# Hybrid RWKV-7 and sparse-attention block: in the turned slots of the middle stage, the level work goes ahead of the pieces

## The chip, the cores and the metric

One Trainium2 chip runs the same program on 8 cores. Each core computes the rows of its own 128 positions of the output, and repeats for itself the part of the sequence that these need. The cores exchange nothing. The metric is the device time of the slowest core in microseconds (us), as the median over runs.

## The reference, cut to what matters

The input is one sequence of 1024 rows of 1024 numbers. One block does this:

```
h = rms_norm(x);  z = h @ w_in                      # one wide projection
y = concat(RWKV7(z_a), sparse_attention(z_b)) @ w_out
x = x + rms_norm(y)
x = x + rms_norm(square(relu(rms_norm(x) @ w1)) @ w2)
x = x + rms_norm((p @ w_ple) * sigmoid(rms_norm(x) @ w_gate))

# RWKV7: 8 heads, a 64x64 state each, step by step over 1024 positions
sa    = state @ (-kk)
state = state * w + outer(sa, kk * a) + outer(v, k)
o     = state @ r
```

Sparse attention scores all keys for each query, keeps the best 256 and takes a softmax over these; it also has 8 heads of 64.

## The kernel before, in words

The kernel has three stages. `project` makes the projections and the index scores. `mix_heads`, the middle stage, runs the RWKV-7 recurrence and the sparse attention. `from_mix_on` does the output projection, the feed-forward part and the gate.

The middle stage treats the 8 RWKV heads as two halves (h = 0 and 1) of 4 heads each. The sequence is cut into 8 tiles of 128 positions, and a tile into two chunks of 64. Inside a chunk the recurrence is written with the inverse of a triangular 64x64 matrix. The inverses of its 16x16 diagonal blocks are there beforehand; two **levels** join them to blocks of 32 and then of 64. A level is a product on TensorE (`product_of`, L1150), a copy of it on ScalarE (`level_copies`, L1422), a sum on TensorE (`sum_of` L1160 and, at level 0 only, also `turned_sum_of` L1166), and a masked write on VectorE (`level_steps`, L1533). The **pieces** are all the rest of a tile: turning the factors of the next tile (`turn`, L1238), copying them off PSUM (L1446, L1448), masked products of keys (L1251 and L1262 on TensorE, L1570 and L1576 on VectorE), spreading the diagonal blocks (L1591), passing through the inverse (L1177, L1195, with their copies L1431 and L1436), reading from the state (L1208, then `values_and_u` L1543 on VectorE) and adding to it (L1227, then L1554 on VectorE and L1497 on GpSimd). Every TensorE instruction of 32-bit data shows as two records, so 8 matmuls of one level product are 16 rows.

All this is written out as a list of **slots**, numbered g; ten slots make a period, and a period serves one tile. In slot g half 0 stands at step g mod 10 and half 1 at step (g - 5) mod 10, so one of them is at an even step and the other at an odd one. Products of levels stand at steps 2 and 6, sums at steps 4 and 8. An odd slot is a *turned* slot: its order on TensorE is the mirror image of that of an even slot. Each engine walks the slots in order and does in each what is its own; engines are held together by semaphores alone. The odd slots hold level work of half 1 only:

- slot 1: `turn` of half 1, pieces `turn_w` of half 0 (L1195), level 1 product of half 1
- slot 3: `into_state` of half 0 (L1227), pieces `multiply_second` of half 1 (L1262), level 1 sum of half 1
- slot 5: no level work
- slot 7: pieces `multiply_first` of half 0 (L1251) and `from_state` of half 1 (L1208), level 0 product of half 1
- slot 9: pieces `own_chunk` of half 0 (L1273) and `from_state` of half 1 (L1208), level 0 sum of half 1

The attention heads lie between: each odd slot begins with one of five steps of one head (L1293 twice, L1300 twice, L1305 on TensorE), so a period takes one head. Periods are numbered from 0 to 8; heads run in 0 to 7. Half 0 has its levels of tile p in the even slots of period p; half 1 has level 0 of tile p in slots 7 and 9 of period p, and level 1 in slots 1 and 3 of period p + 1.

The lines that the change touches stand in the loops over slots of three engines: TensorE (`turns`, `into_states`, `pieces`, `level_products`), ScalarE (`piece_copies`, `level_copies`) and VectorE (`piece_steps`, `level_steps`). GpSimd and the DMA queue are not touched.

Of the kernel before, what the change touches and what calls it, by code (L numbers as in the profile page):

```python
# [964 lines left out]
def mix_heads(nc, io, kept, rw, sk, inverses, tail):  # L965
# [19 lines left out]
    with Scope(nc) as ctx:  # L985
# [145 lines left out]
        def _(pe):  # L1131
            def await_turned_bank(n, h):

                tiles = first_sums_before(n, 1 - h)
                if tiles:
                    pe.wait_ge(level_added[1 - h], LV * (tiles - 1) + 1)
# [17 lines left out]
            def await_sums(h, s, l):  # L1154
                pe.wait_ge(level_x_copied[h], LV * s + l + 1)
                need(pe, level_added[h], LV * s + l)
# [162 lines left out]
            def level_products(n, both):  # L1319
                sums = [(h, s, SUM_AT.index(k)) for h, s, k in both if 0 <= s < TILES and k in SUM_AT]  # L1320
                products = [(h, s, PRODUCT_AT.index(k)) for h, s, k in both if 0 <= s < TILES and k in PRODUCT_AT]
                for h, s, l in sums:
                    await_sums(h, s, l)
                    if l == 0:
                        await_turned_bank(n, h)
                for h, s, l in products:
                    await_products(h, s, l)
                for hd in range(HH):
                    for h, s, l in sums:
                        sum_of(h, s, l, hd)  # L1330
                    for h, s, l in products:
                        product_of(h, s, l, hd)
                    for h, s, l in sums:
                        if l < LV - 1:
                            turned_sum_of(h, s, l, hd)

            def pieces(both):
                for h, s, k in both:
                    if k == 0:
                        through_inverse(h, s - 1)  # L1340
                    elif k == 1:
                        turn_w(h, s - 1)
                    elif k in (2, 4):
                        from_state(h, s - 1, k // 4)
                    elif k == 7:
                        multiply_first(h, s + 1)
                    elif k == 8:
                        multiply_second(h, s + 1)
                    elif k == 9:
                        own_chunk(h, s + 1)  # L1350

            def into_states(both):
                for h, s, k in both:
                    if k in (3, 5):
                        into_state(h, s - 1, k // 5)
# [9 lines left out]
            for n, both in enumerate(slots()):  # L1365
                if n % 2:
                    head_step(n)
                    turns(both)
                    into_states(both)
                    pieces(both)  # L1370
                    level_products(n, both)
                else:
                    level_products(n, both)
                    pieces(both)
                    into_states(both)
                    turns(both)
                    head_step(n)
                if n == TURN_AT + 1:
                    for h in range(2):
                        pe.wait_ge(level_added[h], LV * (TILES - 1) + 1)  # L1380
                if n in (TURN_AT + 1, TURN_AT + 2):

                    pe.wait_ge(out_copied, 1)
                    mix(n - TURN_AT - 1, range(UNIT_K))
                if (0, OWN_TILE + 1, 9) in both:

                    pe.wait_ge(y_gated[0], 1)
                    mix(NH, range(0, 2))
# [7 lines left out]
        def _(act):  # L1396
# [21 lines left out]
            def level_copies(both):  # L1418
                for h, s, k in both:
                    if 0 <= s < TILES and k in PRODUCT_AT:  # L1420
                        act.wait_ge(level_x[h], LV * s + PRODUCT_AT.index(k) + 1)
                        act.activation(xs[h][:, :, :], ps_product[h], ACT.Copy).then_inc(level_x_copied[h], 1)  # L1422

            def piece_copies(both):
                for h, s, k in sorted(both, key=lambda at: at[2] != 6):
                    f, t = s + 1, s - 1
                    if k == 0:
                        if 0 <= t < TILES:
                            act.wait_ge(tg_done[h], t + 1)
                            need(act, u_ready[h], 2 * t)  # L1430
                            act.activation(tg[h][:, :, :], bank[h][:, 0, 0:HH * N].rearrange("p (h w) -> p h w", h=HH), ACT.Copy).then_inc(tg_copied[h], 1)  # L1431
                    elif k == 1:
                        if 0 <= t < TILES:
                            act.wait_ge(wt_done[h], t + 1)
                            w_in_place = fac(t)[:, 2 * h:2 * h + 2, A_F, :]
                            act.activation(w_in_place.rearrange("f q (c t) -> f q c t", c=2), bank[h][:, :, 0:2 * N].rearrange("f c (q t) -> f q c t", q=2), ACT.Copy).then_inc(wt_copied[h], 1)  # L1436
                    elif k in (2, 4):
                        c = k // 4
                        if t == OWN_TILE:
                            act.wait_ge(ws_done[h], 2 * t + c + 1)  # L1440
                            act.activation(osb[h][half[c], :, :].rearrange("p (e q) v -> p e (q v)", e=2), bank[h][half[c], :, c * 2 * N:(c + 1) * 2 * N], ACT.Copy).then_inc(r_copied[h], 1)
                    elif k == 6 and 0 <= f < TILES:
                        act.wait_ge(turned[h], f + 1)
                        need(act, kb_done[h], 2 * (f - 1))
                        flat = bank[h][:, :, :].rearrange("p b (q w) -> p (b q) w", q=2)
                        act.activation(tm[h][f % 2][:, :, :, :, :].rearrange("p x q e v -> p x (q e v)"), flat[:, 0:3, :], ACT.Copy).then_inc(by_time[h], 1)  # L1446
                        for c in range(2):
                            act.activation(vu[h][f % 2][half[c], c, :, :].rearrange("p (e q) v -> p q e v", e=2),  # L1448
                                           flat[half[c], 3, :].rearrange("p (q e v) -> p q e v", q=2, e=2), ACT.Copy).then_inc(by_time[h], 1)
                    elif k == 6 and t == OWN_TILE:  # L1450
                        act.wait_ge(averaged[h], HH)
                        act.wait_ge(eps_set, 1)
                        act.activation(std[h][:, :], mv[h][:, :, 1], ACT.Sqrt, bias=gn_eps[:, 0:1]).then_inc(rooted[h], 1)
                    elif k == 8 and t == OWN_TILE:
                        act.wait_ge(y_turned[h], 1)
                        for q in range(2):
                            p = 2 * h + q
                            act.activation(ysum[h][:, q, :], bank[h][:, 1, q * P:(q + 1) * P], ACT.Identity, bias=ln[:, p, 1:2], scale=ln[:, p, 0:1]).then_inc(y_scaled[h], 1)
                    elif k == 9 and 0 <= f < TILES:
                        act.wait_ge(own_products[h], f + 1)  # L1460
                        need(act, tg_done[h], f - 1)
                        act.activation(gg[h][f % 2][:, :, :], bank[h][:, 0, 0:HH * N].rearrange("p (h w) -> p h w", h=HH), ACT.Copy).then_inc(own_copied[h], 1)

            for n, both in enumerate(slots()):
                exponentials = head(n) and head(n)[0] == "logits"
                if not exponentials:
                    head_step(n)
                if n % 2:
                    piece_copies(both)
                    level_copies(both)  # L1470
                else:
                    level_copies(both)
                    piece_copies(both)
                if exponentials:
                    head_step(n)
# [24 lines left out]
        def _(dve):  # L1500
# [101 lines left out]
            for slot, both in enumerate(slots()):  # L1602
                if slot == 0:
                    dve.wait_ge(tab_loaded, 16)
                if slot % 2:
                    head_step(slot)
                    piece_steps(both)
                    level_steps(both)
                else:
                    level_steps(both)  # L1610
                    piece_steps(both)
                    head_step(slot)
# [379 lines left out]
```

## Time and profile before

| | |
|---|---|
| median of 3 runs | 662.17 us (662.03 to 663.24) |
| profiled execution | 664.66 us |
| its span, slowest core (4) | 663.0 us |
| spans of the 8 cores | 656.1 to 663.0 us |
| middle stage on core 4, about | 325 to 530 us |
| TensorE busy over the span | 89% |
| VectorE, ScalarE, GpSimd busy | 67%, 43%, 17% |

The span runs from the first to the last instruction of a core; the profiled execution's time is 1.66 us longer than its slowest core's span. Busy is the share of the span in which the engine had an instruction running.

### The profile page before, as it was taken

To read this page: it belongs to the slowest core of one execution; us is meant where nothing else is said; L and a number is where in the kernel's file an instruction comes from. 1 tells how busy PE (TensorE), PEld (TensorE's weight loads), DVE (VectorE), ACT (ScalarE), POOL (GpSimd) and SP (SyncE) were. 2 spreads that over 40 slices of the span, in tenths; PEclk is the share of its full clock that TensorE was granted. 3 is DMA by queue.
4 is the path that set the end of the run, shared out by engine and by line. 5 is a ranking of instruction groups with operands and counts; after the bars stand their busy time and mean duration, and the time that the engine had idled before them with its cause. 6 is when DMAs were issued, how large, how long until landed. Compare 5 with 4: busy or idle time off the path is not lost. (4 is left out here: it accounts for less than half of the span.)

```text
span 663.0 us, 13759 instructions; the slowest of 8 cores (656.1 to 663.0 us)
## 1 busy us (share of the span) xinstructions
PE 589.4 (89%) x5818; PEld 453.4 (68%) x5818; DVE 441.3 (67%) x786; ACT 287.3 (43%) x425; POOL 112.3 (17%) x89
## 2 busy tenths in 40 slices
PE   6798898999799989999489888898897788999995
PEld 2267675677577778999467777677774347888864
DVE  3892646898989894799125445445443279999874
ACT  3442236355245521120134444444442087777763
POOL 0293111423342431211000011111000000000000
PEclk9679799899999989999759999999998799999998
DMA  8519601107351768423460330122065099999910
GB/s 240 179 36 176 170 0 50 46 24 216 89 151 29 202 162 235 153 64 65 129 210 3 125 134 8 62 67 66 3 231 185 1 300 324 336 347 349 344 68 32
DMA packets 54573, 92.98 MB, mean 140 GB/s; under 512 B 17072, under 2 KB 37584, under 8 KB 49136
## 3 DMA queue, kind: packets, MB, share of 16 engines
q1 hardware_dynamic: 54512, 92.10, 45.6%
q8 instruction: 46, 0.75, 0.5%
q14 instruction: 15, 0.12, 0.1%
HBM read 80.03 MB, written 12.06 MB: 139 GB/s over the span
## 5 line engine op out<-in xcount | busy, mean ns | idle before, releaser
L138 PE MATMUL acc<-h_hi,w_hi 128*128 128x512 f32 x224 | 94.5, 422 | 5.5 <-ACT z_v L423 2.7
L139 PE MATMUL acc<-h_hi,w_lo 128*128 128x512 f32 x224 | 91.5, 408 | 0.0
L140 PE MATMUL acc<-h_lo,w_hi 128*128 128x512 f32 x224 | 90.7, 405 | 0.0
L563 POOL TENSOR_TENSOR w_lo<-w_raw,w_hi 128x1024 fp32r<-128x1024 f32 x18 | 47.2, 2622 | 162.3 <-ACT w_hi L395 162.3
L138 PEld LDWEIGHTS acc<-h_hi,w_hi 128*128 128x128 f32 x224 | 44.2, 197 | 27.4 <-issue 13.7
L140 PEld LDWEIGHTS acc<-h_lo,w_hi 128*128 128x128 f32 x224 | 44.6, 199 | 10.0
L139 PEld LDWEIGHTS acc<-h_hi,w_lo 128*128 128x128 f32 x224 | 44.5, 198 | 8.3
L1815 DVE TENSOR_TENSOR w_lo<-w_units,w_hi 128x2048 fp32r<-128x2048 f32 x20 | 45.7, 2289 | 3.8 <-ACT w_hi L1698 3.3
L1698 ACT ACTIVATE w_hi<-w_units 128x2048 fp32r<-128x2048 f32 x20 | 38.3, 1914 | 7.9 <-PE ps_side_then_acc L140 3.2
L1815 DVE TENSOR_TENSOR w_lo<-x_then_keys_and_values,w_hi 128x2048 fp32r<-128x2048 f32 x17 | 38.8, 2289 | 3.4 <-ACT w_hi L1698 2.9
L1497 POOL TENSOR_TENSOR state<-state_before_decay,chunk_decays 128x128 f32<-128x128 f32 x32 | 12.9, 402 | 160.7 <-DVE state_before_decay L1554 160.7
L1543 DVE TENSOR_TENSOR values_and_u<-ps_pieces,inverse_ak_v 64x256 f32<-64x256 f32 x32 | 13.4, 418 | 36.2 <-PE ps_pieces L1208 30.6
L138 PE MATMUL acc<-w_hi,h_hi 128*128 128x256 f32 x128 | 36.4, 284 | 0.0
L139 PE MATMUL acc<-w_hi,h_lo 128*128 128x256 f32 x128 | 36.2, 283 | 0.0
L140 PE MATMUL acc<-w_lo,h_hi 128*128 128x256 f32 x128 | 36.2, 283 | 0.0
L1570 DVE TENSOR_TENSOR masked_products<-ps_pieces,shape_table_but_identity 128x256 f32<-128x256 f32 x16 | 6.8, 423 | 43.5 <-PE ps_pieces L1251 29.6
L1698 ACT ACTIVATE w_hi<-x_then_keys_and_values 128x2048 fp32r<-128x2048 f32 x17 | 32.6, 1917 | 7.1 <-PE ps_up L140 3.5
L138 PE MATMUL ps_up<-w_hi,h_hi 128*128 128x512 f32 x64 | 25.8, 403 | 2.2 <-DVE h_lo L1854 2.2
L395 ACT ACTIVATE w_hi<-w_raw 128x1024 fp32r<-128x1024 f32 x18 | 19.0, 1054 | 17.5 <-PE acc L140 9.3
L1446 ACT ACTIVATE keys_by_time<-ps_pieces 128x768 f32<-128x768 f32 x16 | 13.0, 810 | 30.2 <-PE ps_pieces L1238 30.2
L140 PE MATMUL ps_up<-w_lo,h_hi 128*128 128x512 f32 x64 | 25.1, 391 | 0.0
L139 PE MATMUL ps_up<-w_hi,h_lo 128*128 128x512 f32 x64 | 25.0, 390 | 0.0
(306 smaller groups left out, 1428.2 us busy)
## 6 DMA issues: line engine op xcount, KB each, us to landing
w_units<-w_units SPq DMA_DIRECT2D x24, 1024.0 KB, 11.9
x_then_keys_and_values<-w_units SPq DMA_DIRECT2D x17, 1024.0 KB, 11.9
w_raw<-w_in SPq DMA_DIRECT2D x31, 512.0 KB, 4.8
rwkv_factors<-bias_then_factors SPq DMA_DIRECT2D x16, 512.0 KB, 8.2
work_then_factors<-rwkv_factors SPq DMA_DIRECT2D x32, 256.0 KB, 4.4
x_then_keys_and_values<-xT SPq DMA_DIRECT2D x16, 256.0 KB, 8.3
bias_skewed<-bias_then_factors SPq DMA_DIRECT2D x8, 192.0 KB, 11.2
inverted_blocks<-bias_then_factors SPq DMA_DIRECT2D x16, 64.0 KB, 2.5
```

Of the source, the lines that this page charges most:

```text
L138: pe.matmul(out, a_hi, b_hi, start=first, stop=False)
L139: pe.matmul(out, a_lo, b_hi, start=False, stop=False)
L140: return pe.matmul(out, a_hi, b_lo, start=False, stop=last)
L395: act.activation(w_hi[:, f % RING, :], w_raw[:, j % RAW, :], ACT.Copy).then_inc(w_rounded, 1)
L563: pool.tensor_tensor(w_lo[:, f % RING, :], w_raw[:, j % RAW, :], w_hi[:, f % RING, :].bitcast(F32), ALU.subtract).then_inc(w_split, 1)
L1446: act.activation(tm[h][f % 2][:, :, :, :, :].rearrange("p x q e v -> p x (q e v)"), flat[:, 0:3, :], ACT.Copy).then_inc(by_time[h], 1)
L1497: pool.tensor_tensor(state[h][:, :, :], grown[h][:, :, :], kept.decays[:, 2 * h:2 * h + 2, n:n + 1].broadcast_to([P, 2, N]), ALU.mult).the ...
L1543: dve.tensor_tensor(vu[h][t % 2][a, c, :, :].rearrange("p (e q) v -> p e (q v)", e=2), bank[h][a, :, c * 2 * N:(c + 1) * 2 * N], tg[h][a, ...
L1570: dve.tensor_tensor(mx[h][f % 2][:, 0, :, :], by_head[h][:, :, 2 * N:3 * N], strict, ALU.mult).then_inc(cut1[h], 1)
L1698: act.activation(wh[:, u % WR, :, :].rearrange("p k c -> p (k c)"), raw[u % RAW_RING], ACT.Copy).then_inc(rounded, 1)
L1815: dve.tensor_tensor(wl[:, u % WR, :, :].rearrange("p k c -> p (k c)"), raw[u % RAW_RING], wh[:, u % WR, :, :].rearrange("p k c -> p (k c)" ...
```

## The change

In the odd slots, three engines swap two calls. TensorE issues the level products and sums ahead of the pieces, ScalarE makes the level copies ahead of the copies of pieces, and VectorE does the level steps ahead of the steps of pieces. What stands first in an odd slot on TensorE (the attention head's step, `turns`, `into_states`) stays first; on VectorE, however, the steps that follow `into_states` are part of `piece_steps` and now come behind the level steps, and on ScalarE the copies that follow `turns` are part of `piece_copies` and come behind the level copies. No instruction is added or taken away, and no wait is changed.

```diff
@@ block.tensor, the loop over slots
                     head_step(n)
                     turns(both)
                     into_states(both)
+                    level_products(n, both)
                     pieces(both)
-                    level_products(n, both)
                 else:
                     level_products(n, both)
                     pieces(both)
@@ block.scalar, the loop over slots
                 if n % 2:
+                    level_copies(both)
                     piece_copies(both)
-                    level_copies(both)
                 else:
                     level_copies(both)
                     piece_copies(both)
@@ block.vector, the loop over slots
                 if slot % 2:
                     head_step(slot)
+                    level_steps(both)
                     piece_steps(both)
-                    level_steps(both)
                 else:
                     level_steps(both)
                     piece_steps(both)
```

## Rows read from the trace of the kernel before

**Rows 1.** Busy time by stretch, core 4: us, each engine's busy us, PEclk, DMA.

```profile
341.00:493.00 152.00, 136.40 (x3234) 112.67 (x3228) 73.79 (x241) 68.11 (x155) 15.71 (x34) 0.99 0.21 70
560.00:640.00 80.00, 80.00 (x359) 65.04 (x358) 72.31 (x47) 60.26 (x48) 0.00 (x0) 1.00 0.91 315
```

**Rows 2.** Waits of TensorE, 341 to 493 us: total us, times, longest.

```profile
PE ps_pieces L1251 <- ACT values_and_u L1448: 6.8, 6, 1.1
PE ps_pieces L1208 <- ACT work_then_factors L1436: 4.6, 7, 0.7
PE ps_pieces L1208 <- POOL state L1497: 1.9, 5, 0.4
```

**Rows 3.** Timeline, slots 1 and 2 of period 4: start, us, instruction [idle before <-releaser].

```profile
416.28 0.46 PE L1195 MATMUL ps_pieces<-inverse_and_transpose,keys_by_time 64*64 64x64 f32 x16
416.57 1.10 PE L1150 MATMUL ps_levels_then_acc<-inverse_and_transpose,masked_products 64*64 64x64 f32 x32
418.32 0.27 PE L1208 MATMUL ps_pieces<-state,work_then_factors 64*64 64x64 f32 x2 [0.65 <-ACT work_then_factors L1436]
...
416.39 0.81 ACT L1446 ACTIVATE keys_by_time<-ps_pieces 128x768 f32<-128x768 f32 x1 [2.07 <-PE ps_pieces L1238]
...
417.89 0.38 ACT L1436 ACTIVATE work_then_factors<-ps_pieces 128x256 f32<-128x256 f32 x1
...
418.17 0.38 ACT L1422 ACTIVATE level_product<-ps_levels_then_acc 128x256 f32<-128x256 f32 x1
```

**Rows 4.** Timeline, slots 3 and 4 of the same period.

```profile
421.15 0.15 DVE L1520 TENSOR_SCALAR minus_maximum<-maximum 128x1 f32<-128x1 f32 x1
421.23 0.29 DVE L1554 TENSOR_TENSOR state_before_decay<-ps_pieces,state 128x128 f32<-128x128 f32 x1
...
421.77 1.06 DVE L1533 COPY_PREDICATED inverse_and_transpose<-shape_table_but_identity,ps_levels_then_acc 128x256 f32<-128x256 uint32 x2
...
421.60 0.40 POOL L1497 TENSOR_TENSOR state<-state_before_decay,chunk_decays 128x128 f32<-128x128 f32 x1 [6.50 <-DVE state_before_decay L1554]
...
422.15 0.35 PE L1208 MATMUL ps_pieces<-state,work_then_factors 64*64 64x64 f32 x5 [0.38 <-POOL state L1497]
```

**Rows 5.** Timeline, slots 7 and 8 of the same period.

```profile
426.41 0.60 PE L1300 MATMUL ps_side_then_acc<-identity,probabilities 128*128 128x128 f32 x4
428.14 0.46 PE L1251 MATMUL ps_pieces<-work_then_factors 64*64 64x64 f32 x16 [1.13 <-ACT values_and_u L1448]
...
428.78 0.53 PE L1150 MATMUL ps_levels_then_acc<-inverse_and_transpose,masked_products 64*64 64x64 f32 x11
429.10 0.27 PE L1160 MATMUL ps_levels_then_acc<-inverse_and_transpose,level_product 64*64 64x64 f32 x2
...
429.95 0.28 PE L1227 MATMUL ps_pieces<-values_and_u,keys_by_time 128*64 128x64 f32 x2
...
429.12 0.43 DVE L1543 TENSOR_TENSOR values_and_u<-ps_pieces,inverse_ak_v 64x256 f32<-64x256 f32 x1
```

**Rows 6.** Timeline, slot 9 of period 3 and slot 0 of period 4.

```profile
411.96 0.62 PE L1273 MATMUL ps_pieces<-values_and_u,masked_products 64*64 64x64 f32 x13
...
412.60 0.27 PE L1160 MATMUL ps_levels_then_acc<-inverse_and_transpose,level_product 64*64 64x64 f32 x1
...
413.21 0.68 PE L1177 MATMUL ps_pieces<-lower_ak_v,inverse_and_transpose 64*64 64x64 f32 x16
413.82 0.45 PE L1227 MATMUL ps_pieces<-values_and_u,keys_by_time 128*64 128x64 f32 x8
...
410.69 0.99 DVE L1591 TENSOR_TENSOR inverse_and_transpose<-diagonal_inverses,shape_table_but_identity 128x128 f32<-128x128 f32 x4
412.92 0.42 DVE L1543 TENSOR_TENSOR values_and_u<-ps_pieces,inverse_ak_v 64x256 f32<-64x256 f32 x1 [1.25 <-PE ps_pieces L1208]
413.45 0.73 DVE L1533 COPY_PREDICATED inverse_and_transpose<-shape_table_but_identity,ps_levels_then_acc 128x512 f32<-128x512 uint32 x1
```

**Rows 7.** Busy time by stretch, core 0, columns as in rows 1.

```profile
485.40:488.80 3.40, 1.96 (x30) 1.81 (x30) 0.41 (x1) 0.32 (x1) 0.31 (x1) 1.00 0.97 323
488.80:492.20 3.40, 3.12 (x51) 2.80 (x50) 1.02 (x2) 0.39 (x1) 0.31 (x1) 0.50 0.90 313
```

## The prediction

> **What bounds the kernel now.** I read first the busy time by stretch. In the 152 us of the middle stage that the levels fill, TensorE is busy 136.4 us at the full clock (0.99), VectorE 73.8, ScalarE 68.1, and the DMA engines 21% [rows 1]. So TensorE sets the pace, and 15.6 us of it are idle. The second view, TensorE's own waits, says where they lie: three places that return once a period. L1251 waits for `by_time` copies of ScalarE (6.8 us, 6 times, about 1.13 each), L1208 for the copy of `w` L1436 (4.6 us, 7 times, 0.65 each), L1208 again for the state from GpSimd (1.9 us, 5 times, 0.38 each) [rows 2]. The third view is the timeline of one period, of some 20.3 us, for what stands ahead of each wait. Last, the tail: from 560 to 640 us TensorE is busy 80.00 of 80 us [rows 1], and its weights are loaded as buffers come free, so it hides nothing of a stage that ends later; what the middle stage loses or wins I count in full.
>
> The swap moves no work between engines. It costs where an engine now does level work that nobody waits for (the next level step is two slots away) ahead of a piece that TensorE wants in the next slot; it pays where TensorE used to idle ahead of its pieces. There are four kinds of slot to go through.
>
> **Slot 1: later by 0.98 us.** Before, the `by_time` copies start at 416.39, right behind `turn`; then come the copy of `w` (417.89 to 418.27) and, last, the level copy. TensorE begins slot 2 with a level product that needs neither, runs out of it at 416.57 + 1.10 = 417.67, and idles until `w` is there, 418.32 [rows 3]. After, the level copy stands first on ScalarE, and all the others queue behind it. It can't start before its product ends. The product now follows `turn` directly, at 416.28; the 16 rows of one product take about 0.63 (32 in 1.10, at 0.47 less for 16), so 416.91, and with 0.06 for the semaphore the copy runs from 416.97 to 417.35. The first `by_time` copy starts at 417.37 in place of 416.39: 0.98 later, and so is `w`. TensorE's end at 417.67 does not move, since the same 48 rows lie ahead. Its wait grows from 0.65 to 1.63. Bounds: 0.38 if only the copy itself counted, 1.0 if all does; I take 0.98, since ScalarE has no idle time between these copies. Periods 1 to 7: 7 x 0.98 = 6.9. Period 8 has no `turn`, and only the 0.38 of the copy: 0.4.
>
> **Slot 3: later by 0.33.** VectorE ends the head's maximum at 421.30, starts L1554 (state before decay) at once, GpSimd follows at 421.60, and TensorE's L1208 of slot 4 waits 0.38 for it [rows 4]. Now one level step comes ahead of L1554. Two of them take 1.06, of which the second, at level 0, takes 0.73 [rows 4, 6], so the first holds up its follower for 0.33. Its sum is ready in time: it moves ahead of L1262 on TensorE and is over near 421.0. L1554, the state and L1208 all move by 0.33. Bounds 0 and 0.44, the step's whole length. Seven periods: 2.3.
>
> **Slot 7: earlier by 0.32.** Here the swap pays. TensorE ends the head's transposes at 427.01 and idles 1.13 us until 428.14 [rows 5]. The level product, now ahead, fits into that hole. L1251 starts no earlier, as ScalarE's order in this slot is the same, but behind L1208 the sum of slot 8 follows at 428.78 in place of 429.10: 0.32 won. What is late next is `values_and_u` (429.12 to 429.55), which L1227 needs; at 429.95 - 0.32 = 429.63 it is just in time. So the hole of 1.13 gives back only 0.32 of the product's 0.63, because matmuls behind one another overlap. Bounds 0 and 0.63. I count it for periods 1 to 5 (-1.6); in 0 and 6 the masked products of VectorE come too late for any gain, and in 7 there is no `multiply_first` and `from_state` only moves back, about +0.25.
>
> **Slot 9: later by 1.03.** Before, VectorE spreads the blocks (L1591, four, 410.69 to 411.68) under the head's 2 us of L1305, and then does `values_and_u` as soon as L1208 is done (412.92), and the level step last (413.45). `into_state` L1227 in slot 0 starts at 413.82 without a wait [rows 6]. After, the level step stands first, and waits for the sums. These start when L1305 is out of the way, at 411.96 in place of 412.60; the step follows their start by 0.85 as before (412.60 to 413.45), at 412.81. It holds the next up for some 0.64, the four L1591 take 0.9 up to the start of the next, and `values_and_u` starts at 414.35 and ends at 414.77. L1227 then starts near 414.85, 1.03 late. TensorE's way there is shorter: 0.61 of sums (412.60 to 413.21) no longer cover ScalarE's copy between L1273 and L1177, and L1177 comes near 413.8. Bounds: 0.6 (that uncovered copy alone) and 1.1. Periods 1 to 6: 6 x 1.03 = 6.2. In period 0 there is no `values_and_u`, and the 0.61 alone count; in period 7 there is no L1591, and about 0.5 remain: together 1.1.
>
> **The sum.** 6.9 + 0.4 + 2.3 - 1.6 + 0.25 + 6.2 + 1.1 = 15.55, or 15.5 us. In a whole period that is 0.98 + 0.33 - 0.32 + 1.03 = 2.0 of 20.3. The profiled execution had 664.66 us; with the same surroundings it would be 680.2. The median of the runs is 2.49 lower, and a wait on a chip's own engines has no reason to differ between runs: 662.17 + 15.5 = 677.7. All terms at their low ends give 7 x 0.38 + 0 - 5 x 0.63 + 6 x 0.6 + 1.5 = 4.6; at their high ends 7.4 + 3.1 + 0.3 + 6.6 + 1.1 = 18.5.
>
> **The clock** is the one cost that no term holds. On core 0 TensorE worked 1.96 of 3.40 us, with one hole in it, and the 3.40 us behind that ran at 0.50, which is 1.2 GHz; waits of 1.13 us in the stage leave the clock at 1.00 [rows 1, 2, 7]. The new wait of 1.63 us lies between the two. A stretch of 3.4 us at half the clock costs at most half of it, 1.7 us. I take none in the forecast, since the work around the wait is dense, and keep up to five (8.5) for the range. The Trainium skill, "TensorE: Matmul & The Clock Gate", section "HAM oscillation — how this bites in real kernels", tells of a kernel in which each wait for data lowers the clock, so that every next tile starts cold; by that rule all seven waits of slot 1 would be followed by a slow stretch, 12 us on top. The one hole of core 0 agrees with it, the waits of 1.13 us do not [rows 2, 7].
>
> **The rivals.**
> - *The delays overlap.* A wait that grows makes the next one shrink, as all are in one loop through the state: then only the largest of a period, 1.03, would count, less 0.32, some 7 x 0.7 + 1.5 = 6.5, 668.7 us. For it: the waits are all on chains through the state. Against: each of the four begins at an instruction of TensorE that has itself waited for the former one (`turn`, the head's logits, L1305), and the timeline shows no slack between.
> - *The clock falls* behind the waits of 1.63: three to five times, 1.4 us each, 4 to 7 us on top: 683 us. For and against as said above.
> - *The other side: faster.* VectorE and ScalarE are idle half of the stage [rows 1]. If ScalarE's level copy slipped into the idle 2.07 us ahead of `by_time` [rows 3], and VectorE's step into that ahead of `values_and_u` (1.25) [rows 6], nothing would be later and slot 7's gain would stay: 5 x 0.32 = 1.6, 660.6 us. The point that decides is the level copy's start: it would have to come before `turn` is done, at 416.3. The product that it waits for is issued behind `turn`, and I see no way.
> - *No change*: the gain of slot 7 at its high end and costs at the bottom of theirs, within 1.3 us of before.
>
> **How the numbers follow.** The forecast 0.57, with 674.5 to 680.5 as its own range; overlap 0.14; clock 0.20; faster 0.05; no change 0.04. The time is that of the forecast, 677.7. The range reaches from 668.5 (the overlap) to 686 (five slow stretches). A change of 0.2%, 1.3 us, is about what a measurement of this kernel can tell from none. Slower by more: 0.57 + 0.14 + 0.20 = 0.91; within: 0.04; faster: 0.05.
>
> **What would show it.** In the profile after: the wait of L1208 for L1436 near 1.63 in seven places, and that for the state near 0.71; the wait of L1251 down to some 0.5; a new wait of L1227 for `values_and_u` in slot 0, and L1591 on VectorE behind the level step; periods of some 22.3 us. The forecast is wrong if the period stays near 20.3, if L1227 in slot 0 shows no wait, or if PEclk in the stage falls below 0.95.

## The result and the profile after

The changed kernel takes 680.16 us (median of 4 runs, 678.80 to 682.29); the kernel before, 662.70 (4 runs). The ratio is 1.0263, with a 95% interval from 1.0229 to 1.0298: slower by 17.5 us. In some of the batches below most executions fell into a slower state of the chip; of such executions no time is used.

The profiled execution is one of 682.29 us, with a span of 680.6 us on its slowest core, 6. TensorE's waits in its middle stage answer to [rows 2] (us in total, times, longest):

```profile
PE ps_pieces L1208 <- ACT work_then_factors L1436: 10.9, 7, 1.6
PE ps_pieces L1251 <- ACT values_and_u L1448: 3.1, 6, 0.5
PE ps_pieces L1177 <- ACT lower_ak_v L1462: 2.7, 7, 0.6
PE ps_pieces L1208 <- POOL state L1497: 2.1, 3, 0.7
PE ps_pieces L1227 <- DVE values_and_u L1543: 2.1, 7, 0.5
```

The wait for `w` has grown from 0.65 to 1.55 each, that for the state from 0.38 to 0.71, that for `by_time` has shrunk from 1.13 to 0.52, and two are new, both of them between slots 9 and 0. (Where the state's wait is missing, in four of seven periods, the sums ahead of it ran at half the clock and covered it.)

Slots 1 and 2 of period 6, beside [rows 3] (timeline: start, us, instruction, [idle before <-releaser]):

```profile
468.03 0.51 PE L1150 MATMUL ps_levels_then_acc<-inverse_and_transpose,masked_products 64*64 64x64 f32 x10
...
468.55 0.40 PE L1195 MATMUL ps_pieces<-inverse_and_transpose,keys_by_time 64*64 64x64 f32 x12
468.78 0.63 PE L1150 MATMUL ps_levels_then_acc<-inverse_and_transpose,masked_products 64*64 64x64 f32 x16
470.96 0.27 PE L1208 MATMUL ps_pieces<-state,work_then_factors 64*64 64x64 f32 x2 [1.55 <-ACT work_then_factors L1436]
...
468.76 0.38 ACT L1422 ACTIVATE level_product<-ps_levels_then_acc 128x256 f32<-128x256 f32 x1 [3.03 <-PE ps_levels_then_acc L1150]
469.04 0.81 ACT L1446 ACTIVATE keys_by_time<-ps_pieces 128x768 f32<-128x768 f32 x1
...
470.53 0.38 ACT L1436 ACTIVATE work_then_factors<-ps_pieces 128x256 f32<-128x256 f32 x1
```

ScalarE now idles 3.03 us, until the product is done, where it idled 2.07 before; only then come the level copy, `by_time` and `w`, one behind the other. TensorE is through its products at 469.41 as early as before, and stands for 1.55.

Slot 9 of period 5 and slot 0 of period 6, beside [rows 6]:

```profile
463.69 0.73 DVE L1533 COPY_PREDICATED inverse_and_transpose<-shape_table_but_identity,ps_levels_then_acc 128x512 f32<-128x512 uint32 x1 [1.98 <-PE ps_levels_then_acc L1166]
464.32 0.88 DVE L1591 TENSOR_TENSOR inverse_and_transpose<-diagonal_inverses,shape_table_but_identity 128x128 f32<-128x128 f32 x4
465.11 0.41 DVE L1543 TENSOR_TENSOR values_and_u<-ps_pieces,inverse_ak_v 64x256 f32<-64x256 f32 x1
...
464.62 0.68 PE L1177 MATMUL ps_pieces<-lower_ak_v,inverse_and_transpose 64*64 64x64 f32 x16 [0.35 <-ACT lower_ak_v L1462]
465.57 0.34 PE L1227 MATMUL ps_pieces<-values_and_u,keys_by_time 128*64 128x64 f32 x4 [0.27 <-DVE values_and_u L1543]
```

VectorE idles 1.98 us in wait for the sums, in a place where before it spread the blocks (L1591); now these come between the level step and `values_and_u`, for which L1227 waits.

Last, the clock (stretch, its length, busy us of TensorE, its weight loads, VectorE, ScalarE and GpSimd, then PEclk, DMA share and GB/s): the whole from the first to the last head, then 3.4 us behind one of the long waits and what follows, all on core 6.

```profile
350.20:505.70 155.50, 134.64 (x3012) 110.08 (x3005) 69.01 (x225) 62.07 (x144) 14.56 (x32) 0.96 0.19 64
...
383.70:387.10 3.40, 3.38 (x88) 3.23 (x85) 2.86 (x12) 1.24 (x2) 1.09 (x2) 0.50 0.43 176
387.10:392.30 5.20, 4.75 (x91) 3.90 (x88) 0.99 (x6) 3.17 (x7) 0.40 (x1) 1.00 0.01 3
```

Before, the stage stood at 0.99 to 1.00 [rows 1]. Now each core has four or five slow stretches between its first and last head, each 3.4 us at 0.50 (two cores have one of 6.8), and each begins 1.0 to 2.2 us behind a wait of 1.55 us. Of the 7 x 8 such waits 33 are followed by one; why the others are not, no run shows. Over the whole stretch between the heads PEclk is 0.95 on three cores and 0.96 on five.

The heads' L1305 starts are good marks for a period. Before they lie 20.28 us apart, now 21.99 where the clock stays up, and 22.7 to 23.0 in most whole periods with a slow stretch. From the first to the last head it was 139.7 us, and it is 155.5 to 157.4 on the eight cores.

### The profile page after: what moved, and what is told of

Same layout as the page of the kernel before. It is cut to its first block and busy times, and to the rows that moved or that the text cites. A ratio compares the mean times of both kernels' runs of the same rounds, so it can differ in the third digit from the quotient of the medians.

```text
span 680.6 us, 13759 instructions; the slowest of 8 cores (673.3 to 680.6 us)
## 1 busy us (share of the span) xinstructions
PE 596.8 (88%) x5818; PEld 459.2 (67%) x5818; DVE 443.4 (65%) x786; ACT 286.5 (42%) x425; POOL 111.3 (16%) x89
## 5 line engine op out<-in xcount | busy, mean ns | idle before, releaser
L1533 DVE COPY_PREDICATED inverse_and_transpose<-shape_table_but_identity,ps_levels_then_acc 128x512 f32<-128x512 uint32 (+1 forms) x32 | 18.8, 586 | 23.3 <-PE ps_levels_then_acc L1166 16.3
L1208 PE MATMUL ps_pieces<-state,work_then_factors 64*64 64x64 f32 x256 | 15.5, 236 | 15.0 <-ACT work_then_factors L1436 12.8
L1160 PE MATMUL ps_levels_then_acc<-inverse_and_transpose,level_product 64*64 64x64 f32 x512 | 26.3, 247 | 0.0
```

The costliest lines, as they stand in the source:

```text
L1160: last = pe.matmul(ps_sum[h][b, hd, :], xs[h][b, hd, :], tt[h][s % 2][b, 1, hd, :], start=True, stop=True)
L1208: last = pe.matmul(bank[h][half[1 - c], e, at:at + N], fac(t)[k, 2 * h + q, A_F, half[c]], state[h][k, q, :], start=True, stop=True)
L1533: dve.copy_predicated(tt[h][s % 2][:, x, :, :], region(l, x), levels[:, both_at, :, :]).then_inc(level_added[h], 1)
```

## The experiments

My theory was the forecast's, mended by what this profile shows: four delays in four slots, which add up, and on top a clock that falls behind the longest wait. The rivals: the delays overlap, and the largest counts; the slow stretches come from the thinner work of the whole stage, not from one wait; it is TensorE's order alone that costs.

All readings below are differences between starts of instructions on one core in the profile of each run, in us: L1305 to L1227 covers slots 9 and 0, L1293 to L1208 slots 1 and 2, L1227 to L1208 slots 3 and 4, L1251 to L1227 slots 7 and 8. The last columns are the period in which no slow stretch lies, and the slow stretches of one core between its first and last head.

| kernel | 9 to 0 | 1 to 2 | 3 to 4 | 7 to 8 | period | slow stretches |
|---|---|---|---|---|---|---|
| before | 3.80 | 4.12 | 2.16 | 1.78 | 20.28 | 0 |
| slot 1 alone | 3.80 | 5.01 | 2.16 | 1.78 | 21.18 | 2 or 3 |
| slot 3 alone | 3.80 | 4.12 | 2.47 | 1.78 | 20.59 | 0 |
| slot 7 alone | 3.80 | 4.12 | 2.16 | 1.49 | 19.98 | 0 |
| slot 9 alone | 4.60 | 4.12 | 2.16 | 1.78 | 21.08 | 0 |
| all four (the change) | 4.60 | 5.01 | 2.47 | 1.49 | 21.99 | 4 or 5 (2 to 5 when run again) |
| TensorE alone | 4.26 | 4.12 | 2.16 | 1.49 | 20.45 | 0 |
| blocks first | 4.26 | 5.01 | 2.47 | 1.49 | 21.65 | 2 to 4 |
| filled wait | 4.60 | 5.01 | 2.47 | 1.49 | 21.99 | 0 (1 on two cores) |

**One slot at a time.** The swap is made in one of the four slots only, on all three engines; for slot 1:

```diff
+    LEVELS_AHEAD = (1,)
@@ TensorE, odd slots
                     into_states(both)
+                    if both[0][2] in LEVELS_AHEAD:
+                        level_products(n, both)
                     pieces(both)
-                    level_products(n, both)
+                    if both[0][2] not in LEVELS_AHEAD:
+                        level_products(n, both)
@@ ScalarE and VectorE alike, with level_copies and level_steps
```

> Levels ahead in slot 1 alone, on all three engines. Theory (four separate delays that add up, and a clock that falls behind the long wait): the wait of L1208 for L1436 is 1.55 us as in the full change, from L1238 to that L1208 3.96 in place of 3.06, a period without a slow stretch 20.28 + 0.90 = 21.18 us, a slow stretch of 3.4 us behind about half of these waits, some 0.8 each; 7 x 0.9 + 0.4 + 4 x 0.8 = 9.9, about 672.6 us. Rival (the delays overlap in one loop, the largest counts): slot 1 alone would bring the period nearly to the 21.99 of the full change. Rival on the clock (falls come from the lower share of work over a whole period): with only one wait grown, no fall.

It took 673.94 us, with the kernel before at 665 beside it. The period of 21.18 is the theory's to the hundredth. The clock's rival expected no fall here, and there are two or three slow stretches on every core, each again 1.1 to 2.2 us behind a wait of 1.55 us (21 of 56 such waits). Of TensorE's waits between the first and the last head, each is as long as before but for the first line:

```profile
PE ps_pieces L1209 <- ACT work_then_factors L1440: 10.9, 7, 1.6
PE ps_pieces L1252 <- ACT values_and_u L1452: 5.6, 5, 1.1
PE ps_pieces L1209 <- POOL state L1501: 1.9, 5, 0.4
```

(Lines of this kernel lie one to four below those of the kernel before; the stretch is shorter than in [rows 2] and holds one wait less in the second line.) A slow stretch makes a period of 22.1 of one of 21.18, so it costs 0.9.

> Levels ahead in slot 3 alone. Theory: the wait of L1208 for the state 0.71 in place of 0.38, a period 20.28 + 0.31 = 20.59 us, no slow stretch, 7 x 0.31 = 2.2, about 664.9 us. Rival (overlap): nothing to be seen beside a larger wait, but alone it would still be 0.31, so this run only gives its term of the sum.

Period 20.59, as expected; 666.42 us, no slow stretch.

> Levels ahead in slot 7 alone. Theory: this is the half that pays: the wait of L1251 0.52 in place of 1.13, a period 20.28 - 0.29 = 19.99 us, 5 x 0.29 less 0.25 in the last period = 1.2, about 661.4 us, ratio 0.998. Rival (a matmul group moved into a wait wins its whole length): 0.6 a period, 3 us, 659.6 us, ratio 0.9955. Rival (no gain, as the next wait takes it): 662.7 us.

Period 19.98, ratio 0.9962 with an interval from 0.9942 to 0.9982: a gain, but of 0.4% only. The wait has shrunk by 0.61, but the period by 0.30. From the first to the last head it is 138.5 us in place of 139.7, which is 1.2 us. The measured time fell by more, some 2.5 us; of the rest the profile shows no cause in this stage, and the stretch from the last head to the end of the stage, which varies from 32 to 36 us between cores of one execution, leaves it open. A second measurement of this kernel, which gives no ratio:

> Levels ahead in slot 7 alone, once more beside the version with the copy of w first. Theory: periods of 19.99 us, 1.2 us off, ratio 0.998; the first measurement gave 0.994 to 0.998.

Its periods are again 19.98, its times 663.0 and 663.6 us.

> Levels ahead in slot 9 alone. Theory: L1305 to L1227 of slot 0 takes 4.60 us in place of 3.80, a period 20.28 + 0.80 = 21.08 us, no slow stretch as no single wait grows beyond 0.5; 6 x 0.8 + 1.1 = 5.9, about 668.6 us. Rival (overlap): nearly the whole 1.7 of the full change.

Period 21.08, no slow stretch on any core; 668.84 us. Beside slot 1 alone this answers the rival of the thinner work. The two runs do the same work, their periods differ by 0.10 us, and TensorE is busy for 87% of the stretch between the heads in both; slow stretches come only with the wait of 1.55 us (slot 1 alone on core 7, then slot 9 alone on core 2, columns as above):

```profile
346.40:494.40 148.00, 128.18 (x3008) 105.56 (x3004) 69.73 (x225) 62.80 (x144) 14.59 (x32) 0.98 0.25 62
347.00:492.00 145.00, 126.66 (x3013) 103.16 (x3009) 67.86 (x224) 62.78 (x144) 14.63 (x32) 1.00 0.19 62
```

Taken together, 0.90 + 0.31 - 0.30 + 0.80 = 1.71 a period, and the full change has 21.99 - 20.28 = 1.71. To the hundredth, the delays of a period do not overlap. That rival is gone.

**Which engine's order costs.** The swap on TensorE alone:

> The swap on TensorE alone; ScalarE and VectorE keep their order of before. Theory (the costs are made by the two copying engines): slot 1 costs nothing (by_time and w as before: from L1293 of slot 1 to L1208 of slot 2 4.12 us), slot 3 nothing (2.16), slot 7 wins its 0.29 (1.49), and slot 9 is late by the 0.61 of sums that come ahead of L1273 (L1305 to L1227 about 4.4): period 20.28 - 0.29 + 0.6 = 20.6 us. Rival (it is TensorE's order that costs): 21.99 as in the full change.

663.96 us; period 20.45. Slots 1 and 3 cost nothing and slot 7 pays in full, so of the 1.71 us only 0.17 is TensorE's own: 0.46 in slot 9 (I expected 0.6) less the 0.29 of slot 7. The rest, 1.54, comes only when ScalarE and VectorE change their order too, and do level work while TensorE waits for a piece. (Their swap without TensorE's was not run.)

**What makes slot 9 late.** In the full change VectorE spreads the blocks ahead of the level step, in slot 9 only:

```diff
                 if slot % 2:
                     head_step(slot)
+                    for h, s, k in both:
+                        if h == 0 and k == 9 and 0 <= s + 1 < TILES:
+                            spread_blocks(h, s + 1)
                     level_steps(both)
                     piece_steps(both)
```

> The full change, but in slot 9 VectorE does the four L1591 ahead of the level step, in the time in which it would wait for the sums. Theory (slot 9's 0.80 is the level step plus L1591 ahead of values_and_u): values_and_u is 0.8 earlier, and the next to be late is L1177 for ScalarE's copy, so L1305 to L1227 takes 3.65 + 0.61 = 4.26 us in place of 4.60, 0.34 off each period: 21.65 us. Rival (it is TensorE's uncovered copy L1462 that sets slot 9): 4.60 as before, period 21.99.

L1305 to L1227 is 4.26, the period 21.65, both as the theory had it; 676.56 us. Of slot 9's 0.80, then, 0.34 is L1591 in VectorE's way, and 0.46 the sums ahead of L1273, which leave ScalarE's copy behind L1273 uncovered. The waits show the second take over where the first was: L1227 waits no more, L1177 still does (the line of L1208 and L1436, as in the full change, is left out).

```profile
PE ps_pieces L1208 <- POOL state L1497: 3.2, 5, 0.7
PE ps_pieces L1251 <- ACT values_and_u L1448: 3.1, 6, 0.5
PE ps_pieces L1177 <- ACT lower_ak_v L1462: 2.7, 7, 0.6
```

**What brings the clock down.** The full change with work that nobody needs put into the long wait: the level product of slot 2 is computed three times in place of once, into the same place.

```diff
+                if both[0][2] == 2:
+                    for hd in 2 * list(range(HH)):
+                        for h, s, l in products:
+                            product_of(h, s, l, hd, last_time=False)
                 for hd in range(HH):
                     for h, s, l in sums:
                         sum_of(h, s, l, hd)
```

> The full change, but in slot 2 TensorE computes half 0's level product three times in place of once, the first two into the same place: 32 more rows, 0.88 us of work that nobody needs, all inside the wait of L1208 for L1436. Theory (the clock falls behind the single long wait): that wait goes from 1.55 to about 0.67 us, the period stays at 21.99 us, no slow stretch is left in the stage between the heads, and the time falls by 4 x 0.9 = 3.5 us against the full change beside it: more work, less time. Rival (the clock follows the mean load of the stage, or the falls cost nothing): slow stretches and time as in the full change, or 0.88 x 7 = 6 us more if TensorE had no room there.

> The full change once more, on this chip, beside the run with the filled wait. All theories: period 21.99 us, with a slow stretch 22.7 to 23.0; three to five slow stretches on each core between the first and the last head; ratio to before 1.022 to 1.030.

The full change took 678.88 and 682.18 us here (ratio 1.025, 1.0211 to 1.0289), with two to five slow stretches on a core, behind 30 of its 56 waits of 1.55 us. The filled one took 675.19 and 675.40: 5 us less, with more work. On core 3, from its first to its last head, the clock stays at 1.00:

```profile
342.00:494.20 152.20, 135.44 (x3236) 111.37 (x3228) 68.69 (x225) 62.09 (x144) 14.56 (x32) 1.00 0.20 66
```

This run's slowest core, 0, waits for `w` 0.6 us each time, as before the change, and has another kind of hole, one of 1.3 us, for which the profile shows no releaser:

```profile
PE ps_pieces L1208 <- POOL state L1501: 4.6, 7, 0.7
PE ps_pieces L1208 <- ACT work_then_factors L1440: 4.3, 7, 0.6
...
PE ps_pieces L1273 <- issue: 1.3, 1, 1.3
```

Two cores have one slow stretch, right behind that hole; six have none. On core 3 the whole periods are 21.99 (22.83 in period 6, which holds the core's own tile). So the period's 1.71 and the clock are two separate costs. The useless products also raise TensorE's busy share, from 87% to 89%, so this run alone does not part the long wait from the load of the stage; slots 1 and 9 alone do, and lay the clock to the wait. The 152.2 us of core 3 also part the bill: 12.5 us for the orders (152.2 against 139.7), 3.3 to 5.2 for the clock (155.5 to 157.4 in the full change).

**A version drawn from this.** If what counts is which copy TensorE needs next, `w` should come ahead of `by_time` wherever it can be ready under other work:

```diff
+    LEVELS_AHEAD = (7,)
@@ TensorE, odd slots
                     head_step(n)
+                    if both[0][2] == 1:
+                        pieces(both)
                     turns(both)
                     into_states(both)
-                    pieces(both)
-                    level_products(n, both)
+                    if both[0][2] in LEVELS_AHEAD:
+                        level_products(n, both)
+                    if both[0][2] != 1:
+                        pieces(sorted(both, key=lambda at: at[2] == 7))
+                    if both[0][2] not in LEVELS_AHEAD:
+                        level_products(n, both)
@@ ScalarE, piece_copies
-                for h, s, k in sorted(both, key=lambda at: at[2] != 6):
+                for h, s, k in sorted(both, key=lambda at: at[2] != 1):
@@ ScalarE and VectorE, slot 7: as in slot 7 alone
```

> A version drawn from what paid and what cost, on the order of before. (1) Slot 7 on TensorE: the level product and from_state of half 1 go ahead of multiply_first. (2) Slot 1 on TensorE: turn_w ahead of turn. (3) ScalarE in slots 1 and 6 copies w (L1436) ahead of the three by_time copies, under the time in which it waits for turn. Theory (what counts is which copy TensorE needs next, and whether it is ready under other work): in slot 2 from_state no longer waits 0.65 for w, and multiply_first comes 0.3 earlier, as by_time ends 0.3 later than before; in slot 7 the hole of 1.13 takes product and from_state, and L1227 of slot 8 comes 0.3 to 0.4 earlier: period 20.28 - 0.3 - 0.35 = 19.6 us, 6 x 0.65 = 4 us, about 0.994 of before. Rival (by_time is now the late one in slot 2 and takes all back): slot 7's 0.3 alone, 19.98, ratio 0.997. Rival (the swap on ScalarE costs as in the full change): slower than before.

The period is 19.73, 0.55 shorter than before and 0.25 shorter than with slot 7 alone; no wait for L1436 is left between the heads. What each of its three parts gives was not tried. No ratio came of this batch, and one time that can be used, 662.44 us.

> The version with the copy of w first, once more for its time. Its trace gave periods of 19.73 us and a one-off hole in the second. Theory: 6 x 0.55 and the smaller gains at both ends = about 3 to 4 us off, less that hole of 0.3 to 1.7 us: ratio 0.994 to 0.998. Rival (the hole takes all): 1.000.

661.9 to 664.8 us; again 19.73. But in the second period seven of eight cores lose another 0.3 to 2.6 us to holes of the kind just shown. On the slowest core, 3, there is one there and one behind the last head, and a slow stretch follows each:

```profile
PE ps_pieces L1252 <- ACT values_and_u L1455: 3.4, 12, 0.5
PE ps_pieces L1209 <- POOL state L1504: 1.9, 5, 0.4
PE ps_levels_then_acc L1167 <- issue: 1.7, 1, 1.7
PE ps_levels_then_acc L1161 <- issue: 1.3, 1, 1.3
```

Core 6, all but free of them, needs 136.8 us from the first to the last head, core 3 139.4. The slowest core counts, so no gain over slot 7 alone (661.6 to 663.6 us) shows. This batch gives no ratio to the kernel before. Slot 7 alone is thus the best version with a ratio of its own, 0.9962.

## Why the prediction was right, and where not

The direction, the size and the mechanism of the four delays hold: 677.7 us were forecast, 680.16 came, and the four waits are in the places and on the engines that were named. Two of its steps missed, in opposite directions, and hide each other in the sum. That the total came within 2.5 us is in part luck: the orders cost less than forecast, and the clock, put at nothing, made up for it.

- *Slot 1*, forecast 0.98: measured 0.90 (a period of 21.18 against 20.28). The mechanism is exact, each copy queues behind the level copy. The term was a little too large because two ScalarE copies follow each other at 0.28 us, from 468.76 to 469.04, and not at the copy's whole 0.38 and a gap; the same step is in [rows 3] between L1436 and L1422, and I read over it.
- *Slot 3*, forecast 0.33: 0.31.
- *Slot 7*, forecast -0.32: -0.29. That the hole gives back half of the work put into it held, and that there is no gain in the period that holds a core's own tile, too: with slot 7 alone it stays at 20.83, and in the full change it grows by 2.0, not 1.71.
- *Slot 9*, forecast 1.03: 0.80. The queue on VectorE was right, and its parts were over-sized: L1591 to `values_and_u` takes 0.79 (464.32 to 465.11), not 0.9, as the four take 0.99 in [rows 6] and 0.88 behind a level step; the rest are the level step, which starts 0.07 earlier behind L1305 than forecast, and smaller steps. The lower bound of 0.6, from the uncovered copy alone, was really 0.46.
- *The sum*: for the stretch from the first to the last head the terms give 14.6 (15.5 less the 0.5 of slot 9 in period 7 and the 0.4 of slot 1 in period 8), and 12.5 were measured with the clock up. The step is over-sized by 2.1 us: 1.5 in slot 9 (6.8 forecast, 5.3 in the run of slot 9 alone) and 0.6 in slot 1. So the whole period is 21.99 and not some 22.3.
- *The clock*, forecast none: this step failed. The sentence that took none "since the work around the wait is dense" was wrong. Slow stretches followed 33 of the 56 long waits and cost 3.3 to 5.2 us. The price for one was bounded at 1.7 and is 0.7 to 1.3: where it fell on slots 3 and 4, the state's wait of 0.71 was gone, and the period was 0.8 longer. The rival of the falling clock had the mechanism and, with three to five falls, the count; its time of 683 stood on terms that were too large. The sign that was to show this, a PEclk below 0.95, was set too low: a cost of some 4 us leaves it at 0.95 to 0.96.
- *The Trainium skill*, "TensorE: Matmul & The Clock Gate", section "HAM oscillation — how this bites in real kernels", has every wait for data followed by a cold start, in a kernel whose waits last about 3 to 5 us. The prediction carried this "every" over to waits about half as long or shorter, and it does not hold for them: here 33 of 56 waits of 1.55 us are followed by a slow stretch, and of the waits of 0.6 us in the same place none. Of the two remedies that the section names, another loop order or padding, the filled wait is like the second: work that nobody needs in place of idle time.
- *The rivals*: overlap is refuted by the sum of four runs, 1.71 against 1.71. Faster needed a level copy ahead of `turn`'s end; it starts at 468.76, behind the product. No change is refuted by the 17.5 us. The stage's end counted in full, as said: from the end of the stage on, the kernel takes 140 to 142 us in both traces.

## What to carry to other kernels

Where engines work in order, put next to each instruction the question who waits for it in the next slot: work that nobody wants for two slots costs its whole step if it stands ahead of work that is wanted in the next, and also the wait for its own input (slot 1: 0.90 us for a copy whose step is 0.28), even on an engine that idles half the time. A swap is worth making one engine and one slot at a time: here three of four slots cost, one paid, and the four add up to the hundredth. And a wait can cost twice, as those of 1.55 us did here and those of 1.13 us did not: once as idle time and once in TensorE's clock behind it. Useless work in the hole can take the second cost back.

## What the runs showed of the hardware

A wait of 1.13 us in dense small matmuls never lowered the clock between the heads (48 waits of L1251 in each of four runs), and one of 1.55 us did in 33, 30, 21 and 22 of 56 cases (the full change twice, slot 1 alone, blocks first), mostly for 3.4 us.

TensorE also showed holes of up to 2.5 us with no releaser ("issue"), those of over 0.5 us all in the second period or behind the last head. Their length alone does not say whether the clock falls: one of 1.26 us was followed by a slow stretch (cores 0 and 1 of the filled run), one of 2.11 us was not (core 7 of the second run with `w` first). In the second period the DMA engines are busy too (0.49 to 0.58 of their time around the hole on core 0 of the filled run):

```profile
365.00:375.00 10.00, 8.76 (x208) 7.32 (x207) 3.07 (x11) 3.46 (x9) 0.78 (x2) 1.00 0.58 143
375.00:385.00 10.00, 8.03 (x167) 6.30 (x164) 5.06 (x18) 2.99 (x6) 1.49 (x3) 0.83 0.49 177
385.00:395.00 10.00, 8.87 (x190) 7.43 (x187) 4.04 (x12) 3.68 (x9) 0.73 (x2) 1.00 0.14 30
```

The traces hold a hint of what they are. There are 66 holes of over 0.5 us from the first head to the end of the stage, in all thirteen traces together. Each ends 0.7 to 1.6 us behind the landing of a DMA packet of 16 KB of the kind "instruction", and 64 of them 1.0 to 1.6 us behind it; of moments drawn at random from the same stretch about one in ten lies so. That TensorE then stands because its next instructions came late fits this, but no run tried it. The holes vary from core to core in one execution. In the second run with `w` first, the hole in the second period and the slow stretch behind it cost the slowest core 2.6 us, more than the 1.7 us that the version wins over slot 7 alone between the heads (136.8 against 138.5).
